# Expert weights read with neighbouring rows on one partition, in pieces of 4 to 16 KB, and the tokens' features taken with a step of eight, in a two-block transformer kernel

## The edit

The expert weights of both blocks are laid on the partitions so that partition p holds neighbouring rows (8p to 8p + 7 of 1024, or 2p and 2p + 1 of 256) in place of rows 128 apart. In the first block a load of gate-up weights then has one piece of 16 KB for each partition, and a load of down weights two of 8 KB (before: eight of 2 KB and four of 4 KB). In the second block a slot of gate or up holds four whole rows of 4 KB, one piece of 16 KB, in place of eight half rows; a slot of down holds four whole rows p, 128 + p and so on, four pieces of 4 KB. The products there go through the rows of one slot and then of the other, and each slot is released by itself, where before both halves of a matrix were released together. To match, the stationary operand of the gather, and in the first block that of the transposes of the gathered tokens, is read with a step of eight floats (the hidden values of the first block with a step of two), and the norm's gains are loaded in the new order by 16 small DMAs at the start, with one more copy in each layer.

```diff
-        w_gu1 = a["w_gate_up"][0].rearrange("g e (k p) f -> p (g e) k f", p=P)
-        w_dn1 = a["w_down"][0].rearrange("g e (c p) d -> p (g e c) d", p=P)
+        w_gu1 = a["w_gate_up"][0].rearrange("g e (p k) f -> p (g e) k f", p=P)
+        w_dn1 = a["w_down"][0].rearrange("g e (p c) d -> p (g e) c d", p=P)
...
-        w_gate2, w_up2, w_down2 = (a[n].rearrange("l e (k p) f -> p (l e) k f", p=P)
-                                   for n in ("w_gate_2", "w_up_2", "w_down_2"))
+        w_gate2, w_up2 = (a[n].rearrange("l e (p k) f -> p (l e) k f", p=P) for n in ("w_gate_2", "w_up_2"))
+        w_down2 = a["w_down_2"].rearrange("l e (k p) f -> p (l e) k f", p=P)
...
+            def load_rows(s, w, i, part):
+                sp.dma_start(krows[s], w[:, i, part * (K // 2):(part + 1) * (K // 2), :]).then_inc(landed2[s], 16)
...
                 if s < 4:
-                    sp.wait_ge(ex2["gu"].sem, ex2["gu"].at((e - 1) * 2 + (s // 2 + 1)))
+                    sp.wait_ge(ex2["gu"].sem, ex2["gu"].at((e - 1) * 4 + (s + 1)))
                 else:
-                    sp.wait_ge(ex2["dn"].sem, ex2["dn"].at(e))
+                    sp.wait_ge(ex2["dn"].sem, ex2["dn"].at((e - 1) * 2 + (s - 3)))
...
+                for g in range(K):
+                    pool.dma_start(row_gain[16 * g:16 * g + 16, i, :], a["gains"][i].rearrange(
+                        "(b k) c -> b k c", k=K)[:, :, 2 * K + g:2 * K + g + 1],
+                                   allow_slow_non_contiguous=True).then_inc(gains_in.sem, 16)
...
+            def wide(o, part, lhs, s0):
+
+                for k in range(4 * part, 4 * part + 4):
+                    for half in range(2):
+                        mm = pe.matmul(o[C * half:C * half + C, :], lhs[k],
+                                       krows[s0 + part][:, k - 4 * part, half * 512:(half + 1) * 512],
+                                       start=(k == 0), stop=(k == K - 1))
+                return mm
...
                     mm = product(bank[c // 4][:, c % 4 * P:c % 4 * P + P],
-                                 [(xn[:, t, c * P:(c + 1) * P], sel[:, t, :]) for t in range(T)])
+                                 [(xn[:, t, c::K], sel[:, t, :]) for t in range(T)])
...
-                    mm = pe.transpose(bank[2][:, c * P:(c + 1) * P], hid[:, c * P:(c + 1) * P], ident)
+                    part = hid[:, c:2 * P:2] if chunks == 2 else hid[:, c * P:(c + 1) * P]
+                    mm = pe.transpose(bank[2][:, c * P:(c + 1) * P], part, ident)
...
-                        mm = pe.transpose(bank[half][:, c * P:(c + 1) * P], xg[:, k * P:(k + 1) * P], ident)
+                        mm = pe.transpose(bank[half][:, c * P:(c + 1) * P], xg[:, k::K], ident)
...
-                            landed(2 * which)
-                            landed(2 * which + 1)
-                            columns(bank[2 + which], [[(xs[:, k, C * j:C * j + C], slot[2 * which + half][:, k, :])
-                                                       for k in range(K)] for half in range(2)])\
-                                .then_inc(X["gu"].sem, 1)
+                            for part in range(2):
+                                landed(2 * which + part)
+                                wide(bank[2 + which], part, [xs[:, k, C * j:C * j + C] for k in range(K)],
+                                     2 * which).then_inc(X["gu"].sem, 1)
...
-                        landed(4)
-                        landed(5)
                         pe.wait_ge(X["hT_ok"].sem, X["hT_ok"].at(it * 2 + (j + 1)))
...
+                        for part in range(2):
+                            landed(4 + part)
+                            wide(bank[4 + j], part, [hidT[:, c * P + C * fh:c * P + C * fh + C]
+                                                     for fh in range(2) for c in range(4)], 4)\
+                                .then_inc(X["dn"].sem, 1)
...
+                v.tensor_copy(layer_gain, small[:, bass.ds(l * K + (321 + 33 * LAYERS), K)]).then_inc(c.sem, 1)
```

More of the change, by code:

```diff
@@ L162 @@
 GATE_STD = 12
-DVE2 = 63
+DVE2 = 64
 def last_of(plan, what, i):
@@ L224, in build @@
         base = sb("base", BASE_N)
-        small = sb("small", 321 + 33 * LAYERS)
+        small = sb("small", 321 + 33 * LAYERS + K * (LAYERS + 1))
         rounds_i = sb("rounds", 1, I32)
@@ L232, in build @@
         slot = [split(ring[:, i * SLOT_COLS:(i + 1) * SLOT_COLS], k=K) for i in range(RING)]
+        krows = [split(ring[:, i * SLOT_COLS:(i + 1) * SLOT_COLS], k=K // 2) for i in range(RING)]
         ident, ones, upto, iota, rank = (base[:, slice(*BASE_AT[n])] for n in ("ident", "ones", "upto", "iota", "rank"))
@@ L321, in build @@
         all_cols = small[:, 320:320 + 33 * LAYERS]
+        row_gain = split(small[:, 321 + 33 * LAYERS:321 + (33 + K) * LAYERS], l=LAYERS)
+        layer_gain = small[:, 321 + (33 + K) * LAYERS:]
         sink, nsink, esink = small[:, 191:197], small[:, 197:203], small[:, 203:207]
@@ L467, in load @@
                 else:
-                    sp.dma_start(ring[:, s * SLOT_COLS:(s + 1) * SLOT_COLS].rearrange("p (c d) -> p c d", d=D),
-                                 w_dn1[:, bass.ds((e4 * 4 + e) * 2, 4)]).then_inc(landed1[s], 16)
+                    sp.dma_start(ring[:, s * SLOT_COLS:(s + 1) * SLOT_COLS].rearrange("p (j c d) -> p j c d", j=2, d=D),
+                                 w_dn1[:, bass.ds(e4 * 4 + e, 2)]).then_inc(landed1[s], 16)
             sp.wait_ge(proj1.sem, len(PROJ1))
@@ L506, in _ @@
                 load2(s, w, 0, c0, n)
-            EXPERT = ((w_gate2, 0), (w_gate2, 512), (w_up2, 0), (w_up2, 512), (w_down2, 0), (w_down2, 512))
+            EXPERT = ((w_gate2, 0), (w_gate2, 1), (w_up2, 0), (w_up2, 1), (w_down2, 0), (w_down2, 1))
+            def load_rows(s, w, i, part):
+                sp.dma_start(krows[s], w[:, i, part * (K // 2):(part + 1) * (K // 2), :]).then_inc(landed2[s], 16)
             def released(s, e):
                 if s < 4:
-                    sp.wait_ge(ex2["gu"].sem, ex2["gu"].at((e - 1) * 2 + (s // 2 + 1)))
+                    sp.wait_ge(ex2["gu"].sem, ex2["gu"].at((e - 1) * 4 + (s + 1)))
                 else:
-                    sp.wait_ge(ex2["dn"].sem, ex2["dn"].at(e))
+                    sp.wait_ge(ex2["dn"].sem, ex2["dn"].at((e - 1) * 2 + (s - 3)))
             def layer(l):
-                for s, (w, half) in enumerate(EXPERT):
+                for s, (w, part) in enumerate(EXPERT):
                     if s < 4:
@@ L523, in layer @@
                         sp.wait_ge(wo2_mm.sem, wo2_mm.at(2 * T, l))
-                    load2(s, w, l * NE2, half)
+                    load_rows(s, w, l * NE2, part)
                 with sp.Fori(1, NE2) as e:
-                    for s, (w, half) in enumerate(EXPERT):
+                    for s, (w, part) in enumerate(EXPERT):
                         released(s, l * NE2 + e)
-                        load2(s, w, l * NE2 + e, half)
+                        load_rows(s, w, l * NE2 + e, part)
             with sp.Fori(0, LAYERS - 1) as l:
@@ L1108, in hidden @@
             def hidden(X, n, per, w):
-                act.wait_ge(X["gu"].sem, X["gu"].at(n * per + 1))
+                act.wait_ge(X["gu"].sem, X["gu"].at(n * per + per // 2))
                 act.activation(silu[:, 0:w], bank[2][:, 0:w], ACT.Silu).then_inc(X["silu"].sem, 1)
@@ L1164, in pair2 @@
                 for j in range(2):
-                    hidden(ex2, it * 2 + j, 2, 512)
+                    hidden(ex2, it * 2 + j, 4, 512)
                     if j:
                         gates(ex2, it)
-                    act.wait_ge(ex2["dn"].sem, ex2["dn"].at(it * 2 + (j + 1)))
+                    act.wait_ge(ex2["dn"].sem, ex2["dn"].at(it * 4 + (j + 1) * 2))
                     for half in range(2):
@@ L1430, in expert_pair @@
                 for n in (it * 2, it * 2 + 1):
-                    v.wait_ge(X["gu"].sem, (n + 1) * 2)
+                    v.wait_ge(X["gu"].sem, (n + 1) * 4)
                     v.wait_ge(X["silu"].sem, n + 1)
@@ L1686, in _ @@
             v.memset(col[11], 0.0).then_inc(layer_done.sem, 1)
-            v.wait_ge(gains_in.sem, 32 * LAYERS)
+            v.wait_ge(gains_in.sem, (32 + 16 * K) * LAYERS)
             with v.Fori(0, LAYERS) as l:
@@ L1700, in scaled @@
                          .then_inc(sg["x"].sem, 1)
+                v.tensor_copy(layer_gain, small[:, bass.ds(l * K + (321 + 33 * LAYERS), K)]).then_inc(c.sem, 1)
+                v.wait_ge(c.sem, c.next())
                 v.tensor_copy(layer_cols, all_cols[:, bass.ds(l * 33, 33)]).then_inc(cols_ready.sem, 1)
@@ L1812, in _ @@
                 v.nop(nofuse=True)
-                expert_round(ex2, l * (NE2 // 2), NE2 // 2, gains[:, 2, :])
+                expert_round(ex2, l * (NE2 // 2), NE2 // 2, layer_gain)
                 v.wait_ge(ex2["added"].sem, ex2["added"].at((l + 1) * (NE2 // 2 * 8)))
```

## The program it belongs to

```python
D_MODEL = 1024; SEQ = 512
N_GROUPS = 4; EXPERTS_PER_GROUP = 8; EXPERT_FF = 256      # first block: 32 experts
DEPTH_2 = 2; N_EXPERTS = 16; EC_CAPACITY = 2; D_EXPERT = D_MODEL

def hierarchical_moe(h, w_group, b_group, w_expert, b_expert, w_gate_up, w_down):
    ...
    for g in range(N_GROUPS):
        gu = jnp.einsum('td,edf->tef', t, w_gate_up[g]).astype(jnp.float32)   # (8, 1024, 512)
        a, b = gu[..., :EXPERT_FF], gu[..., EXPERT_FF:]
        act = jax.nn.silu(a) * b * gate[:, g, :, None]
        y = y + jnp.einsum('tef,efd->td', act, w_down[g].astype(jnp.float32)) # (8, 256, 1024)

def expert_choice_ffn(xn, w_router, w_gate, w_up, w_down):
    cap = EC_CAPACITY * S // N_EXPERTS                    # 64 tokens for each expert
    aff = jax.nn.softmax((xn @ w_router).astype(jnp.float32), axis=-1)
    g, idx = lax.top_k(aff.swapaxes(1, 2), cap)
    xs = xn[bidx, idx]
    hid = jax.nn.silu(jnp.einsum('becd,edf->becf', xs, w_gate)) * jnp.einsum('becd,edf->becf', xs, w_up)
    y = jnp.einsum('becf,efd->becd', hid, w_down) * g[..., None].astype(xn.dtype)   # three 1024 x 1024 matrices
    return jnp.zeros_like(xn).at[bidx, idx].add(y)
```

## The kernel as it stood

| | |
|---|---|
| median of 3 runs | 2562.42 us (2560.39 to 2562.81) |
| span of the profiled execution | 2559.8 us |
| TensorE (PE) busy | 2283.2 us, 89% |
| VectorE (DVE), ScalarE (ACT), GpSimd (POOL) busy | 30%, 20%, 3% |
| DMA | 563.50 MB in 267409 packets, 220 GB/s over the span |

### Its profile

How to read it: one execution, slowest core, us unless ns; L and a number is a source line. 1 busy time by engine, 2 the same in 40 slices (tenths; PEclk the granted TensorE clock), 3 DMA queues, 4 the chain that set the end, 5 groups by cost and what they waited for, 6 DMA issues and landing times.

```text
span 2559.8 us, 26549 instructions
## 1 busy us (share of the span) xinstructions
PE 2283.2 (89%) x10088; PEld 1122.0 (44%) x10088; DVE 761.6 (30%) x1410; ACT 507.9 (20%) x1038; POOL 69.7 (3%) x91
## 2 busy tenths in 40 slices
PE   7988779999959998969989898799989698989996
PEld 3445334444423576434444343334764343434442
DVE  2225534444444255121111111133552311111112
ACT  0032123332321145100111010211451111111011
POOL 1000200000000000000000000000000000000000
PEclk9999989999979999989999999999999899999998
DMA  8040247778451201149999999802010499999995
GB/s 313 0 148 19 82 164 264 262 266 290 166 186 66 81 1 16 63 154 378 387 385 387 387 387 387 322 33 97 17 15 7 158 387 381 387 387 387 387 387 213
DMA packets 267409, 563.50 MB, mean 220 GB/s; under 512 B 5137, under 2 KB 9297, under 8 KB 266945
## 3 DMA queue, kind: packets, MB, share of 16 engines
q1 hardware_dynamic: 263344, 547.64, 58.3%
q0 software_dynamic: 3984, 14.81, 2.4%
HBM read 560.32 MB, written 2.10 MB: 220 GB/s over the span
## 4 chain that ended last, share of the span: by engine, by line
PE 62%; issue 25%; DMA 7%; DVE 4%; ACT 1%; SPq 0%; DVEq 0%; ACTq 0%; POOLq 0%; POOL 0%
PE bank L650 34%; PE bank L714 16%; DMA ring<-in_w_up 5%; PE bank L687 3%; PE bank L745 2%; PE bank L693 2%; PE bank L676 2%; PE bank L665 1%; DMA ring<-in_w_down 1%; DMA ring<-in_w_in 1%; PE bank L894 1%; ACT probs L1094 0%; DVE small L1356 0%; PE bank L728 0%; PE bank L855 0%
## 5 line engine op out<-in xcount | busy, mean ns | idle before, releaser
L714 PE MATMUL bank<-ring,arena 128*64 128x512 f32 x3840 | 856.6, 602 | 64.9 <-DMA ring<-in_w_up 40.7
L714 PEld LDWEIGHTS bank<-ring,arena 128*64 128x64 f32 x3840 | 302.6, 139 | 583.2 <-issue 582.3
L650 PE MATMUL bank<-arena 128*128 128x128 f32 (+5 forms) x1612 | 253.0, 316 | 4.0 <-DVE arena L1409 2.3
L650 PE MATMUL bank<-xT_or_o,ring 128*128 128x512 f32 (+1 forms) x528 | 231.5, 593 | 0.0
L650 PEld LDWEIGHTS bank<-arena 128*128 128x128 f32 (+2 forms) x1612 | 187.1, 172 | 82.6 <-issue 31.3
L1433 DVE TENSOR_TENSOR arena<-arena,bank 128x512 f32<-128x512 f32 x32 | 22.0, 688 | 609.0 <-PE bank L714 609.0
L650 PE MATMUL bank<-ring,arena 128*128 128x512 f32 x352 | 151.6, 592 | 3.5 <-issue 3.5
L650 PEld LDWEIGHTS bank<-xT_or_o,ring 128*128 128x128 f32 (+1 forms) x528 | 97.3, 185 | 130.2 <-issue 127.9
L650 PE MATMUL bank<-arena,probs 128*128 128x128 f32 x1040 | 145.4, 278 | 0.6 <-ACT probs L1106 0.5
L1440 DVE TENSOR_TENSOR h<-h,bank 128x512 f32<-128x512 f32 x128 | 88.0, 688 | 184.7 <-PE bank L745 184.7
L745 PE MATMUL bank<-arena 128*128 128x512 f32 x256 | 122.8, 617 | 22.0 <-ACT arena L1170 22.0
(11 more groups left out here) (271 smaller groups left out, 1699.1 us busy)
## 6 DMA issues: line engine op xcount, KB each, us to landing
ring<-in_w_down SPq DMA_DIRECT2D x80, 2048.0 KB, 15.3
ring<-in_w_gate SPq DMA_DIRECT2D x64, 2048.0 KB, 14.5
ring<-in_w_up SPq DMA_DIRECT2D x64, 2048.0 KB, 18.2
ring<-in_w_gate_up SPq DMA_DIRECT2D x32, 2048.0 KB, 12.8
ring<-in_w_in SPq DMA_DIRECT2D x8, 2048.0 KB, 19.1
ring<-in_w_out SPq DMA_DIRECT2D x6, 2048.0 KB, 18.3
tables<-in_second_const POOLq DMA_DIRECT2D x3, 1328.0 KB, 8.7
tables<-in_rpb POOLq DMA_DIRECT2D x16, 224.0 KB, 7.0
```

Of the source, the lines that this page charges most:

```text
L650: mm = pe.matmul(o, lhs, rhs, start=(i == 0), stop=(i == len(pairs) - 1))
L714: mm = pe.matmul(o[C * n:C * n + C, :], lhs, rhs, start=(i == 0), stop=(i == len(pairs) - 1))
```

## Expected

The prediction took DMA loads to bound the large experts and TensorE the first block. Sum: 2562.4 - 40.7 (waits) - 13 (slow restarts) + 5 (step of eight) = 2514 us, range 2496 to 2575, with 0.73 for faster.

## Timing with the edit

Run time went up by 2.5%.

The changed kernel took 2627.14 us, median of 4 runs (2625.36 to 2628.57), beside 2562.61 us for the kernel before in the same session. The ratio, taken over the single runs and not from these two medians, is 1.0248, 95% interval 1.0234 to 1.0263. The change made the kernel slower by 64.5 us. The profiled execution has a span of 2626.9 us.

What follows compares the result with a forecast made beforehand.

Steps and rivals of the forecast that it cites:

- the loads bound the large experts: Second block, large experts: DMA sets the pace, never idle at 385 GB/s, 65.07 us a pair of experts.
- larger pieces take the loads off the path: Large experts: at 416 GB/s or more a pair's loads need 60.5 us, below what TensorE wants.
- the gain is 54 us: Large experts: 40.7 us of waits and 13 us of slow restarts go, 54 us gained before costs.
- releasing each slot by itself only adds slack: Second block's weight slots: separate release was given no gain of its own in the sum.
- 40.7 us of waits for the up weights: Large experts: TensorE's idle time before the expert products, put down to the up weights, goes; 40.7 us gained.
- 13 us of slow restarts: After each second such wait, 32 product instructions took 8.78 us, not 7.09; some eight times, 13 us gained.
- the step of eight costs 5 us in all: Stationary operand: the gather's weight loads stay hidden beside its products, with little to spare; 5 us allowed in all.
- the strongest way to a slower time: Gather's doubled weight loads surface, 7 us in 16 pairs, plus first block's transposes: 127 us, about 2635 us; slower had 0.19.
- the first block's transposes might surface too, 15 us: First block: with the step of eight, weight loads of the transposes surface, some 15 us, within the slower case.

## Afterwards

### Why the prediction was wrong

**The main cause: the weight loads of the gather.** The second block's gather, the product that fetches the 64 tokens of each of two experts, reads its stationary operand with a step of eight floats, 32 bytes. That doubled it, from 7.34 to 15.43 us in a pair of experts. There are 16 gathers; the first of each layer went from 9.6 to 15.6 us. TensorE's weight loads there went from 192 to 335 ns each. With nothing but this step taken back, the changed kernel took 2497.3 us in place of 2627.1: in it the step alone costs 130 us. All the rest of the change together, the larger pieces and the release slot by slot above all, is worth 2562.9 - 2497.3 = 65.6 us. The difference of the two, 64.2 us, is to within 0.3 us the 64.5 us by which the kernel became slower.

**That the loads bound the large experts: right.** In the kernel before, six pairs took 390.4 us with the DMA never idle at 385 GB/s, and TensorE waited for the up weights in each.

**That larger pieces take the loads off the path: right.** The prediction took the rate of larger pieces from a stretch of 4 KB loads in the first block, 416 GB/s, and concluded that TensorE would become the limit. Without the step a pair took 61.44 us at 410 GB/s, with no wait for weights before the expert products. With the pieces cut back to 2 KB, whole rows and slot by slot release kept, a pair took 65.05 us at 387 GB/s and the kernel 2549.5 in place of 2499.8 us. So 50 us of the gain hang on the size of the pieces.

**That the gain is 54 us, and that releasing each slot by itself only adds slack: both too low.** The prediction added 40.7 us of waits for the up weights and 13 us of slow restarts behind them, where the same 32 products took 8.78 us in place of 7.09. Without the step, TensorE's idle time before the expert products fell by 46.0 us and their busy time by 18.3 us, and the whole gain was 65.6 us. The release slot by slot was given nothing. The variant with pieces of 2 KB that has it was still 13 us faster than the kernel before. Its trace shows the loads starting 3.4 us earlier in a layer and 16 products in place of 32 behind the last one. It differs in the order of the rows and in loads issued in two halves too, so the release is the likely cause but was not tried alone.

**That the step of eight costs 5 us in all: this is the step that failed.** The prediction saw that the gather's 64 weight loads stood beside 64 product instructions, busy 43.3 us against 44.5 us over six pairs, and called them hidden with little to spare. It then allowed 5 us, with no row to say why, for a change that lengthens exactly these loads. It measured 130 us. Over six pairs the loads' busy time grew by 48.6 us, to 91.9, and the products' by 48.5 us, to 93.0: all of the excess showed. One product instruction per 7.34 / 64 = 115 ns became one per 241 ns. The prediction did name this as the strongest way to a slower time, with doubled loads at 7 us a pair and 15 us in the first block, 127 us in all and 2635 us as the end. It was 8.1 us a pair and nothing in the first block, 130 us and 2627 us. So this forecast had the mechanism, and its total came out close partly by luck, as one part was too high and the other too low. Slower times were given one chance in five, and the range ended at 2575 us.

**That the first block's transposes might surface too, 15 us: they did not.** They read the gathered tokens with the same step of eight, and their weight loads went from 140 to 188 ns, but eight of them stayed at 1.05 us (before: 1.04), and one pass of the first block's loop, four experts, went from 23.29 to 23.34 us. The rows of these transposes by source line, before and after (min/median/max in ns):

```profile
L894 PEld LDWEIGHTS bank<-base,arena x128: 138/140/143, 343.5 to 685.3; 128*128 128x128 f32 x128
...
L914 PEld LDWEIGHTS bank<-base,arena x128: 186/188/207, 346.8 to 689.5; 128*128 128x128 f32 x128
```

The traces do not show which of the two operands of a transpose is the one that is loaded, so why they are spared stays open.

**The step's cost does not come from the larger pieces.** With the kernel before unchanged but for the step, at pieces of 2 KB, the gather's weight loads also took 335 ns, and the kernel 2665.8 in place of 2562.9 us. That is 103 us and not 130: TensorE was waiting for weights there, and a part of the longer gather took the place of these waits, which fell from 40.7 to 24.1 us for the up weights.

**Where the cost lies.** With a step of one float a gather took 7.34 us, with two 7.74, with four 15.13, with eight 15.43. What counts here is whether two floats that are read one after the other lie 8 bytes apart or 16. The Trainium skill has this in the page SBUF — State Buffer, section Specifications (TRN2): lines of 16 bytes, with two hits in a line needed for full bandwidth. By that rule the step of eight pays the full price, and the four measurements agree with it.

**None of the step was needed for the gain.** It came with the 16 KB pieces, which want neighbouring rows on a partition. With whole rows of 4 KB, 128 apart, in the second block, the gather as before and the rest of the change kept, the kernel took 2499.8 us, 0.9752 times the kernel before (0.9735 to 0.9768), with 61.45 us a pair.

### What to carry to other kernels

A layout that makes a transfer's pieces larger has to be paid for where the data are read, so look at every operand that must follow it, above all at a stationary operand of small products: if its loads are as busy as the products beside them, the growth of a load can show in full, as it did here. Read the float32 stationary operand of such products with a step of at most two elements, or change the layout so that the piece grows in the direction that needs no step: a whole row of 4 KB in place of two half rows gave the whole gain here. The transposes of the first block, with a step of eight and no cost that shows, are a reminder to measure each place. And when the strongest counter-argument comes with rows that leave it no slack, it belongs in the sum and not behind it.

### What the runs showed of the hardware

- A weight load of 128 x 128 floats took, in the gather, 192, 196, 329 and 335 ns at steps of 1, 2, 4 and 8 floats: a cliff between 8 and 16 bytes, not a slope.
- Loads from HBM ran at 385 to 387 GB/s with pieces of 2 KB, in loads of 2 MB and of 1 MB. With loads of 2 MB they ran at 409 GB/s with pieces of 4 KB and at 410 with two thirds of the bytes in pieces of 16 KB, at TensorE's pace and with no wait of it for weights, at a busy share of 1.02 and 0.99. More than 4 KB brought nothing that this kernel could use; how much more the DMA could have moved was not measured. The Trainium skill has, in the page DMA: Bandwidth & Descriptors, section Why small descriptors are slow (HBM only), an overhead of about 3 cycles for each packet beside one cycle for 32 bytes. An estimate by that overhead alone is 67 cycles for 2 KB and 131 for 4 KB, a rate 2.3% higher; measured was at least 409 against 387 GB/s, 5.7% more. The measurement decides.
- A slower TensorE does not by itself end its waits for loads: with the step in the kernel before, the loads moved only 353 GB/s and TensorE still waited 1.3 us in each pair. The DMA stood idle for 4 us at the start of a pair, until two slots were released together behind the products that read both; that this causes the wait was not tested by itself.
